# The first pair of column tiles of a feed-forward in plain form instead of the seven-product form

## What was changed

The first pair (`m` 0 and 1) is computed in plain form: all eight block products, 96 matmuls for the gate and 96 for the up weights. The gate's go chunk by chunk with the norm, both column tiles and both token halves of a chunk together. The norm's pass now makes high and low parts of all 544 tokens (`halves_of`), with the gain applied on VectorE and the bias on ScalarE. The sums of x are made after the norm, for use from `m` 2 on. `weight_sums(0)` and `weight_sums(1)` are gone, and GpSimd's `weight_sums(2)` stands between its two sums of x. Gate and product are taken straight out of PSUM.

```diff
--- before.py
+++ after.py
+GATE_DONE, UP_FIRST, UP_DONE = 9, 10, 14
+
+
+def halves_of(t, k):
+
+    return t[:, 0:4:3, k, :] if k < KC // 2 else t[:, 1:3, k - KC // 2, :]
...
+        def plain_parts(m, f):
+
+            if plain_home(m, f):
+                return ahi56[:], alo56[:]
+            return ahi03[:, 2 * f:2 * f + 2], alo03[:, 2 * f:2 * f + 2]
+
...
@@ -834,15 +854,17 @@
                 pool.tensor_tensor(hl4[slot][:, 0:SEQ], ht4[slot][:, 0:SEQ], hh4[slot][:, 0:SEQ].bitcast(F32),
                                    ALU.subtract).then_inc(hl_ready, 1)
 
-            weight_sums(0)
-            pool.wait_ge(normed, 4)
+            pool.wait_ge(normed, KC)
             pool.tensor_tensor(tsum[:, 0], x[:, 0:4, HALF:T], x[:, 0:4, 0:HALF], ALU.subtract
                                ).then_inc(q["t14_ready"], 1)
+            weight_sums(2)
             pool.wait_ge(q["t32_ready"], FROM["t32_ready"] + 2)
-            pool.tensor_tensor(bsum[:, 3], x[:, 4:8, 0:HALF], tsum[:, 1], ALU.subtract
+            pool.tensor_tensor(bsum3[:], x[:, 4:8, 0:HALF], tsum[:, 1], ALU.subtract
                                ).then_inc(q["t14_ready"], 1)
-            for j in range(FT // 2):
-                if j:
+            low_h(0, 0)
+            low_h(0, 1)
+            for j in range(1, FT // 2):
...
@@ -1039,11 +1061,11 @@
                         pe.wait_ge(q["kept"], FROM["kept"] + 3 * m + i - 2)
                     if i == 6:
                         pe.wait_ge(q["c_out"], FROM["c_out"] + 3 * m + 3)
-                    if m == 0 and i >= 2:
-                        pe.wait_ge(q["b_low"], FROM["b_low"] + (1, 3, 2, 4, 5)[i - 2])
+                    if m == 2 and i < 2:
+                        pe.wait_ge(ht_ready, FT + i + 1 + ONE)
+                    if m == 2 and i >= 2 and i != 4:
+                        pe.wait_ge(q["b_low"], FROM["b_low"] + (1, 2, None, 3, 4)[i - 2])
                     for k in range(4):
-                        if m == 0 and i < 2:
-                            pe.wait_ge(norm_lo, KC + 4 * i + k + 1)
...
@@ -1051,12 +1073,39 @@
                     last.then_inc(q["a_used"], 1)
 
                 pe.wait_ge(std_ready, 4)
-                back = {(0, 1): 0, (0, 2): 1, (1, 1): 2, (1, 3): 3, (1, 5): 4}
-                for m in range(2):
-                    for i in range(PARTS):
-                        part(m, i)
-                        if (m, i) in back:
-                            rows_back(back[m, i])
+
+                def plain(m, fs, k):
+
+                    for f in fs:
+                        w_hi_, w_lo_ = plain_parts(m, f)
+                        for w, t in ((w_hi_, bh), (w_hi_, bl), (w_lo_, bh)):
+                            for h in range(2):
+                                last = nc.tensor.matmul(ps[:, 2 * f + h, 0:HALF], w[:, k // 4, k % 4, :],
+                                                        halves_of(t, k)[:, h, :],
+                                                        start=(k == 0 and w is w_hi_ and t is bh),
+                                                        stop=(k == KC - 1 and w is w_lo_))
+                    return last
+
+                pe.wait_ge(q["a_low"], FROM["a_low"] + 4)
+                for k in range(KC):
+                    pe.wait_ge(norm_lo, KC + k + 1)
+                    last = plain(0, range(2), k)
+                last.then_inc(q["a_used"], GATE_DONE)
+                rows_back(0)
+                rows_back(1)
+                pe.wait_ge(q["a_low"], FROM["a_low"] + 4 + 1)
+                pe.wait_ge(sg_ready, FT + 1 + ONE)
+                for k in range(KC):
+                    last = plain(1, (0,), k)
+                last.then_inc(q["a_used"], UP_FIRST - GATE_DONE)
+                rows_back(2)
+                rows_back(3)
+                pe.wait_ge(q["a_low"], FROM["a_low"] + 4 + 4)
+                pe.wait_ge(sg_ready, FT + 2 + ONE)
+                for k in range(KC):
+                    last = plain(1, (1,), k)
+                last.then_inc(q["a_used"], UP_DONE - UP_FIRST)
+                rows_back(QT)
...
+            def plain_high(m, f):
+
+                act.wait_ge(q[RAW_IN[m]], FROM[RAW_IN[m]] + 16)
+                if m == 0:
+                    act.wait_ge(w_used[f], USES["ffb"][f])
+                elif f == 0:
+                    act.wait_ge(scaled, 2 * KC)
+                else:
+                    act.wait_ge(q["a_used"], FROM["a_used"] + GATE_DONE)
+                act.activation(plain_parts(m, f)[0], by_four(w_raw[m], f), ACT.Copy).then_inc(q["a_high"], 3 if f else 1)
...
@@ -1644,31 +1700,38 @@
                     else:
                         act.activation(ys[:], ps[:, 4, 0:256], ACT.Copy, scale=ALPHA).then_inc(q["yt_begun"], 1)
 
-                keep(0, 0)
-                keep(0, 1)
-                keep(0, 2)
+                def plain_gate(f):
+
+                    act.wait_ge(q["a_used"], FROM["a_used"] + GATE_DONE)
+                    act.activation(sg4[f][:].rearrange("p (h t) -> p h t", h=2), ps[:, 2 * f:2 * f + 2, 0:HALF], ACT.Silu
+                                   ).then_inc(sg_ready, 1)
+
+                def sum_high(sem_, count, dst, src):
+
+                    act.wait_ge(q[sem_], FROM[sem_] + count)
+                    act.activation(dst, src, ACT.Copy).then_inc(q["b_high"], 1)
+
+                plain_high(1, 0)
+                plain_gate(0)
+                plain_gate(1)
                 act.wait_ge(stored, 16 * KV_STORES)
                 rows_begun(0)
+                plain_high(1, 1)
                 rows_begun(1)
-                high(1, 0)
-                gate_first(0)
-                gate_high(0)
-                high(1, 1)
-                gate_low(0)
-                high(1, 2)
-                high(1, 3)
-                keep(1, 0)
-                keep(1, 1)
+                sum_high("t14_ready", 1, th[:, 0], tsum[:, 0])
+                sum_high("t32_ready", 2, th[:, 1], tsum[:, 1])
+                sum_high("t32_ready", 1, th[:, 2], tsum[:, 2])
+                high(2, 0)
                 rows_begun(2)
-                keep(1, 2)
-                high(2, 0)
                 rows_begun(3)
+                copy_h(0, 0)
+                split_e(0, 0, True)
+                copy_h(0, 1)
                 high(2, 1)
                 rows_begun(4)
                 high(2, 2)
-                copy_h(0, 0)
-                split_e(0, 0, True)
-                copy_h(0, 1)
+                act.wait_ge(q["a_used"], FROM["a_used"] + UP_DONE)
+                sum_high("t14_ready", 2, bh[:, 3], bsum3[:])
...
                 else:
-                    high(0, 0)
-                    high(0, 1)
+                    plain_high(0, 0)
+                    plain_high(0, 1)
...
                     return
-                for k in range(KC + 1):
+                for k in range(KC + 2):
                     if k < KC:
                         act.wait_ge(scaled, KC + k + 1)
-                        affine(bh[:, k // 4, k % 4, :], x[:, k, 0:HALF], k).then_inc(norm_hi, 1)
-                    if k:
-                        act.wait_ge(norm_hi, KC + k)
-                        affine(x[:, k - 1, :], x[:, k - 1, :], k - 1).then_inc(normed, 1)
-                act.wait_ge(q["t14_ready"], FROM["t14_ready"] + 1)
-                act.activation(th[:, 0], tsum[:, 0], ACT.Copy).then_inc(q["b_high"], 1)
-                act.wait_ge(normed, KC)
-                act.activation(bh[:, 2], x[:, 4:8, HALF:T], ACT.Copy).then_inc(q["b_high"], 1)
-                high(0, 2)
-                act.wait_ge(q["t32_ready"], FROM["t32_ready"] + 1)
-                act.activation(th[:, 2], tsum[:, 2], ACT.Copy).then_inc(q["b_high"], 1)
-                act.wait_ge(q["t32_ready"], FROM["t32_ready"] + 2)
-                act.activation(th[:, 1], tsum[:, 1], ACT.Copy).then_inc(q["b_high"], 1)
-                high(0, 3)
-                act.wait_ge(q["t14_ready"], FROM["t14_ready"] + 2)
-                act.activation(bh[:, 3], bsum[:, 3], ACT.Copy).then_inc(q["b_high"], 1)
+                        act.activation(halves_of(bh, k), x[:, k, :].rearrange("p (h t) -> p h t", h=2), ACT.Identity,
+                                       bias=par[:, b + k:b + k + 1]).then_inc(norm_hi, 1)
+                    if k >= 2:
+                        act.wait_ge(norm_lo, KC + k - 2 + 1)
+                        act.activation(x[:, k - 2, :], x[:, k - 2, :], ACT.Identity, bias=par[:, b + k - 2:b + k - 1]
+                                       ).then_inc(normed, 1)
 
...
+            def plain_low(m, f):
+
+                hi, lo = plain_parts(m, f)
+                dve.wait_ge(q["a_high"], FROM["a_high"] + 4 * m + (1, 4)[f])
+                dve.tensor_tensor(lo, by_four(w_raw[m], f), hi.bitcast(F32), ALU.subtract
+                                  ).then_inc(q["a_low"], 3 if f else 1)
+
...
@@ -2124,22 +2182,35 @@
                     dve.tensor_tensor(ht4[f][:, 0:HALF], ps[:, 3, 0:HALF], sg4[f][:, 0:HALF], ALU.mult
```

(103 more changed lines are left out.)

## What the kernel has to compute

```python
D_MODEL = 1024
SEQ = 512
DEC_BATCH = 8
DEC_SEQ = 4
D_FF = ((8 * D_MODEL // 3) + 127) // 128 * 128

def layer_norm(x, g, b):
    xf = x.astype(jnp.float32)
    mu = xf.mean(-1, keepdims=True)
    var = jnp.square(xf - mu).mean(-1, keepdims=True)
    return ((xf - mu) * lax.rsqrt(var + LN_EPS) * g + b).astype(x.dtype)

def post_ln(x, sub, g, b):
    return layer_norm(ALPHA * x + sub, g, b)

def swiglu(x, w_gate, w_up, w_down):
    return (jax.nn.silu(x @ w_gate) * (x @ w_up)) @ w_down
...
        yp = post_ln(yp, mp, ln2_g[l], ln2_b[l])
        ys = post_ln(ys, ms, ln2_g[l], ln2_b[l])
        yp = post_ln(yp, 0.5 * swiglu(yp, ffb_gate[l], ffb_up[l], ffb_down[l]), ln3_g[l], ln3_b[l])
        ys = post_ln(ys, 0.5 * swiglu(ys, ffb_gate[l], ffb_up[l], ffb_down[l]), ln3_g[l], ln3_b[l])
```

## Where the time went without the edit

| what | before |
| --- | --- |
| median of three executions | 1332.93 us (1331.57 to 1336.02) |
| the profiled execution, its own time | 1337.09 us |
| its span in the profile | 1335.5 us |
| TensorE busy | 1262.6 us, 95% |
| VectorE busy | 777.1 us, 58% |
| ScalarE busy | 612.5 us, 46% |
| GpSimd busy | 304.5 us, 23% |
| TensorE's part of the chain that ended last | 83% |

### One profiled run, no edit

One profiled execution on the slowest core, in us unless ns is written; L12 is line 12 of the kernel. 1 busy time (PEld: TensorE's weight loads), 2 busy tenths in 40 slices (PEclk: granted clock), 3 DMA queues, 4 the chain that ended last, 5 costly groups with the idle time before them and its releaser, 6 DMA issues.

```text
span 1335.5 us, 29518 instructions
## 1 busy us (share of the span) xinstructions
PE 1262.6 (95%) x11653; PEld 1151.2 (86%) x11653; DVE 777.1 (58%) x1306; ACT 612.5 (46%) x995; POOL 304.5 (23%) x296
## 2 busy tenths in 40 slices
PE   6989999999999989999989999896799999999995
PEld 5989999999999979999946666695799999999994
DVE  4555366546635593434446666646766666666657
ACT  4565167427726753232135565414654444444434
POOL 1000000000000002000135344002565555555531
PEclk9989999999999999999979999897799999999998
DMA  4788166326616532313268675025133333333311
GB/s 143 210 215 207 49 183 205 106 86 196 208 55 202 169 93 65 68 48 96 82 221 259 206 248 175 17 81 183 49 126 111 112 109 112 111 111 108 98 32 68
DMA packets 193333, 174.25 MB, mean 130 GB/s; under 512 B 22595, under 2 KB 183538, under 8 KB 192820
## 3 DMA queue, kind: packets, MB, share of 16 engines
q1 hardware_dynamic: 187060, 155.64, 39.4%
q0 software_dynamic: 6144, 16.79, 3.7%
HBM read 168.44 MB, written 8.10 MB: 132 GB/s over the span
## 4 chain that ended last, share of the span: by engine, by line
PE 83%; DVE 8%; issue 3%; ACT 3%; DMA 2%; SPq 1%; POOL 0%; POOLq 0%; DVEq 0%; ACTq 0%
PE ps L867 31%; PE ps L1048 17%; PE ps L923 9%; PE ps L997 8%; PE ps L893 3%; PE ps L1360 2%; DMA landing<-in_cache_cmp_kv_dram 1%; PE ps L1331 1%; PE ps L1396 1%; PE ps L1376 1%; PE ps L1445 1%; PE ps L1318 1%; PE ps L1009 1%; PE ps L1387 1%; DVE cb L2552 1%
## 5 line engine op out<-in xcount | busy, mean ns | idle before, releaser
L867 PE MATMUL ps<-xh,ghi 128*128 128x272 f32 x1168 | 244.9, 291 | 2.6 <-DVE glo L1938 1.6
L867 PE MATMUL ps<-xl,ghi 128*128 128x272 f32 x1168 | 242.0, 289 | 0.0
L867 PE MATMUL ps<-xh,glo 128*128 128x272 f32 x1168 | 241.8, 288 | 0.0
L2013 DVE SCALAR_TENSOR_TENSOR x<-ps,x 128x544 f32<-128x544 f32 x176 | 127.3, 724 | 124.0 <-PE ps L923 122.8
L867 PEld LDWEIGHTS ps<-xh,ghi 128*128 128x128 f32 x1168 | 183.8, 189 | 5.1 <-DVE glo L1938 2.1
L867 PEld LDWEIGHTS ps<-xh,glo 128*128 128x128 f32 x1168 | 184.0, 189 | 0.0
L867 PEld LDWEIGHTS ps<-xl,ghi 128*128 128x128 f32 x1168 | 183.9, 189 | 0.0
L1938 DVE TENSOR_TENSOR glo<-graw,ghi 128x1024 fp32r<-128x1024 f32 x73 | 89.3, 1224 | 101.2 <-ACT ghi L1497 99.0
L1544 ACT ACTIVATE perm<-landing 128x1024 f32<-128x1024 f32 x64 | 136.0, 2125 | 26.0 <-DMA landing<-in_cache_cmp_kv_dram 25.6
L460 POOL DMA_DIRECT2D page<-in_cache_sel_kv_dram x128 | 69.8, 546 | 222.2 <-issue 217.7
L1048 PE MATMUL ps<-bh,ahi 128*128 128x272 f32 x352 | 105.5, 300 | 12.1 <-DVE bl L2256 9.4
(11 more groups left out here) (405 smaller groups left out, 2708.3 us busy)
## 6 DMA issues: line engine op xcount, KB each, us to landing
landing<-in_cache_cmp_kv_dram SPq DMA_DIRECT2D x256, 128.0 KB, 2.4
page<-in_cache_sel_kv_dram SPq DMA_DIRECT2D x128, 128.0 KB, 5.0
page<-in_cache_sel_kv_dram POOLq DMA_DIRECT2D x128, 128.0 KB, 5.3
graw<-in_ffa_gate_dram SPq DMA_DIRECT2D x22, 512.0 KB, 4.8
graw<-in_ffa_up_dram SPq DMA_DIRECT2D x22, 512.0 KB, 4.1
draw<-in_ffa_down_dram SPq DMA_DIRECT2D x88, 128.0 KB, 2.6
graw<-in_w_in_dram SPq DMA_DIRECT2D x44, 256.0 KB, 3.4
raw_gate<-in_ffb_gate_dram SPq DMA_DIRECT2D x11, 1024.0 KB, 5.4
```

Of the source, the lines that this page charges most:

```text
L867: last = nc.tensor.matmul(out[:, h, 0:HALF], a[:, k, :], b[:, k, h * HALF:(h + 1) * HALF], start=(k == 0 and a is hi and b is xhi), stop=( ...
L2013: dve.scalar_tensor_tensor(xt, ps[:, 4 + 2 * s:6 + 2 * s, 0:HALF], 0.5, xt, ALU.mult, ALU.add).then_inc(y_added[s], 1)
```

## On the chip

Faster: a run takes 1.2% less time than it did.

| what | before | after |
| --- | --- | --- |
| first timing, median | 1332.29 us | 1318.60 us (1317.42 to 1320.96) |
| ratio of the first timing | | 0.9881 (95% interval 0.9858 to 0.9903) |
| timed again beside it, median | 1335.46 us | 1319.22 us |
| ratio of the second timing | | 0.9897 (95% interval 0.9877 to 0.9918) |
| span of the profile | 1335.5 us | 1315.8 us |

The kernel became 1.0 to 1.2% faster, with 24 matmuls more. The ratios are estimates with an interval and not the quotients of the medians beside them, which are 0.9897 and 0.9878; each interval holds its quotient. The two profiles differ by 19.7 us, more than the medians, so the trace has to be cut into three parts. The cuts are the end of the reciprocals (the last thing ahead of the changed norm pass) and the first block of the down projection (matmuls of line 997 before, 1019 after).

What follows compares the result with a forecast made beforehand. It took TensorE to wait for VectorE until the third product and to be the limit after; that product 12.4 us earlier at best, less 2 to 3 for the sums, left about 10: 1322.9 us, between 1318 and 1331.

Steps and rivals of the forecast that it cites:

- TensorE is not the limit there but waits for VectorE: Where the change acts, TensorE waits for VectorE's parts of x and of its sums; from the third product TensorE limits.
- 24 more matmuls cost 3.1 us: The plain form has 192 matmuls instead of 168, 24 x 0.130 = 3.1 us more on TensorE.
- The forecast of the norm's pass: After the reciprocals VectorE needs two operations of 0.74 us a chunk, 11.9 us for eight chunks.
- The time until the third product: From reciprocals at 925.4 through gate, Silu and up product: third product at 961.2 at best, 12.4 us earlier.
- The first chunk: First normalized chunk of x, ready for the gate at about 928.4, after reciprocals ending at 925.4.
- the slow part: Start of the gate: some 6 us at half clock (24 matmuls), then 72 at full, ending at 943.8.
- The Silu: Between gate and up product: two groups of transposes (2 x 0.87) hide most of it, leaving 1 us.
- a best case: The sum up to the third product, 961.2 "at best", taken as 12.4 us earlier than before.
- What the sums give back: Sums as the next limit after the plain products: they give back about 2 to 3 us, leaving about 10.
- The queue on VectorE: Sums of x, gated product and the weight's low parts queue on VectorE until about 964 to 967 us.
- GpSimd slowing VectorE: A VectorE operation of 1.29 us alone took 2.37 further on, put down to GpSimd working beside it.
- The way to the other side: TensorE at half clock through gate and up: 21.8 us more, third product some 9 us later, about 1342 us.

## Afterwards

### Why the prediction was right in direction and too small in size

The measured times: 1332.3 us before and 1318.6 after, ratio 0.9881 (0.9858 to 0.9903), and 0.9897 (0.9877 to 0.9918) in a second timing. Forecast were 1322.9 us, 10 us less than before, and at least 1318; 0.9881 of the 1332.9 us that it started from is 1317.1, just under that bound and by less than the interval is wide. The part of the kernel that the change touches became 13.0 us shorter, which alone would give 1319.9. So two terms of the sum, below, left out 3.0 us of gain together, and that is the step that failed. What carried the time over the bound are 2.8 us more, which the changed part doesn't hold and whose cause stays open.

**The main cause.** The change gives TensorE 192 matmuls that need only single chunks of the normalized x, where the seven-product form had 24 before it needed sums of x. VectorE, ScalarE and GpSimd make the sums meanwhile. Behind the first chunk TensorE waited 9.7 us in all before the change (3.5 for low parts of x, 3.6 for those of a sum, 2.6 for a result to be taken out of PSUM) and 1.0 after it. From the end of the norm's reciprocals to the first block of the down projection the kernel took 52.9 us before and 39.9 after. With nothing but a wait added, so that the up product starts only when the sums are made, the changed kernel took 51.2 us there, and 0.9993 of the time of the kernel before. With the gate made to wait for the whole norm instead it took 46.9 us and 0.9963. The new norm pass put alone into the kernel before took 52.4 us there and changed nothing in the time (1.0003).

**That TensorE is not the limit there but waits for VectorE, and is the limit from the third product on: right.** All profiles have 357.1 to 357.3 us from the first block of the down projection to the end, so what was won ahead of it reached the end whole.

**That 24 more matmuls cost 3.1 us: borne out as a price.** The products ran at 0.13 us a matmul at full clock; no run takes the 24 away by themselves, and their cost is inside the 13.0 us. The forecast of the norm's pass was 11.9 us (16 x 0.74 is 11.8), and it took 11.2; nothing hung on it but its first chunk.

**The time until the third product was the first term mis-sized: forecast 35.8 us behind the reciprocals "at best", measured 33.9.** It had started 48.2 us behind them before. The first chunk came as forecast (3.0 us). The gate took 14.8 us instead of 15.4: the slow part was 5.4 us and not 6. The Silu was to stand out by 1 us behind two groups of transposes (2.7 us in all), and stood out by nothing: the up product began 1.5 us behind the gate's end, when the transposes were through. Both Silus were done by then, and ScalarE's table load of 1.28 us had run at 931.69 while it waited for the gate to end at 936.5. Cautious terms had been added up and called a best case, and so 12.4 us became a ceiling, where 48.22 - 33.86 = 14.4 were reached.

**What the sums give back was the second: forecast 2 to 3 us, measured 1.4.** The queue on VectorE was to last until 964 to 967 us, on the scale of the kernel before. Its last operation that TensorE waited for ended 38.1 us behind the reciprocals, 963.5 on that scale, and the wait was 1.0 us, in the third product. The sign and the place were right: the wait was for the low parts of the weights behind the sums. Together the two terms make 13.0 us instead of 10.

**GpSimd slowing VectorE: right as a mechanism, and now priced.** The forecast put it down to GpSimd that an operation of 1.29 us took 2.37. With GpSimd's sums left out that operation and the one ahead of it took 2.49 us together instead of 3.58, and a low part of one chunk 0.48 us instead of 2.75. The Trainium skill, "SBUF — State Buffer", section "Who interferes with whom", says that a VectorE instruction with two SBUF inputs contends with a GpSimd instruction that reads SBUF; this trace agrees, as the low part of a chunk has two such inputs and took 2.75 us against 0.48. Leaving GpSimd's sums out of the kernel before brought 7.0 us between the reciprocals and the down projection and 0.9961 in the time, so GpSimd alone is not the 13.0.

**The way to the other side, that TensorE stays at half clock through gate and up, did not come about.** The clock was 0.55 in the first 5 us of the gate's stretch, 0.77 in the next and 1.00 from then on, once the matmuls came without a break. Half clock costs less than was put down, too: 0.23 us a matmul instead of 0.26. The Trainium skill, "TensorE: Matmul & The Clock Gate", section "What's actually happening", has two levels only, 1.2 and 2.4 GHz; by that a stretch at 0.77 is one in which the clock rose partway, and the rows agree, as the gate's matmuls step by 0.23 us at first and by 0.13 after 927 us. The clock was not the cause: with matmuls that nothing reads put into the waits of the kernel before, its first product ran at full clock, its second started 33.6 us behind the reciprocals instead of 33.5, and the time was 1.0022 of before.

**The rest of the difference was not foreseeable from one profile.** The profile of before had its reciprocals at 925.4 us and those of after at 918.7 and 920.1. All of the first difference lies ahead of 873 us, where no changed instruction has run yet. The granted clock from 840 to 880 us was 0.83 in profiles where the reciprocals ended at 924.7 to 926.2 and 0.91 where at 918.7 to 921.4, in kernels with and without the change.

### What to carry to other kernels

Where a fast form needs prepared sums, count the work that TensorE can do without them, and set it against the time that the other engines take to prepare; the first tiles in the plain form can be worth their extra matmuls (here 3.1 us spent, for 16.1 us of waits and slow running saved). Test a claim like this by adding one wait to the new kernel, which leaves all instructions as they are: it brought back 11.2 of 13.0 us here, while speeding up the preparing pass alone brought nothing in the time. Cut a profile at the last untouched instruction and at the first that both kernels share again, as 6.7 of the 19.7 us between two profiles here lay ahead of the change. Adding up cautious terms gives no best case: say for each term what it would be at least.

### What the runs showed of the hardware that was not expected

- Matmuls put into TensorE's idle time made the kernel a little slower (1.0022): it reached its next wait sooner and waited 3.6 us instead of 2.6. Its clock was 0.71 over the 5 us behind that, where it was 1.00 in the kernel before, so that 36 matmuls took 6.08 us instead of 4.79.
- A VectorE operation that started beside a GpSimd one was held until the latter was about done (2.75 us beside one of 2.48 that began with it, and 0.44 alone; another 2.98 us, begun 1.0 into one of 3.47, and 0.69 with GpSimd's sums out), rather than slowed in proportion to its own size. One that took one of its inputs from PSUM was not held (0.42 us beside GpSimd, 0.43 without).
- Low stretches of the clock far from the change differ from profile to profile. The one at 840 to 880 us came out as 0.83 or 0.91, with the same 24 matmuls at 4.8 or 3.3 us, and moved everything behind it by about 3 us (with the one at 660 to 700 us it made 6.7 us between the two profiles).
